# Conditioning sums of a diffusion trunk's merge passes: from TensorE to GpSimd, and the convolution taps of a projection pair in two groups

## The chip, the cores and the metric

The kernel runs on one core of a Trainium2 chip. The metric is the device time of one execution in microseconds (us), the median of several. TensorE (PE in the profile) multiplies matrices, VectorE (DVE), ScalarE (ACT) and GpSimd (POOL) work elementwise, and SyncE (SP) issues most of the transfers. Every engine runs its own queue in order; engines wait for each other with semaphores (`wait_ge`, `then_inc`).

## The reference

One layer of a hybrid trunk over 1024 latent tokens of width 1024. What touches the change is three pieces of it:

```python
sh1, sc1, g1, sh2, sc2, g2 = split(silu(c) @ w_mod + b_mod, 6)      # six vectors of 1024
...
yb = silu(layer_norm(depthwise_conv(a * sigmoid(g), dw_w) + dw_b))   # 31 taps, 512 channels
...
gates = sigmoid(gate_logits)                                         # h @ w_in, 3 x 1024 columns
m = sum_i gates_i * (y_i @ w_branch_i);   x = x + g1 * (m @ w_out)
h2 = rms_norm(x) * (1 + sc2) + sh2;       x = x + g2 * moe(h2)
```

All is float32. `sh1` and `sc1` are made at the kernel's start; the "later conditioning vectors" `g1, sh2, sc2, g2` are wanted only when the gates of the merge are nearly through.

## The kernel before, in words

The change is in the function `branches` (L1922 on). It holds two loops.

**Four projection pairs** (i = 0 to 3) make the convolution's input `a * sigmoid(g)` for four channels of 128. Each pair is seven products on TensorE, in one level of Strassen's scheme: low(w0), high(w0), ws2, ws1, low(w1), ws4, high(w1), of eight matmul records each. GpSimd makes the weight sums ws1, ws2, ws4 of a pair by four 128x512 operations (L2025 to L2030, `conv_weights`). VectorE combines banks: c11 += b, then c22 += a, then c12 += c (L2292, `combine`); high(w1) waits for the combine of c22. Then VectorE writes the gated values (L2323, L2324). Between c11 and c22 it does `TAPS_EARLY[i]` of the convolution's 124 taps (`convolve`, L2304: one scalar_tensor_tensor over 128x1024, both tensors in SBUF, each awaiting the one before): 0, 12, 12, 12.

**Twelve merge passes** (q = 0 to 11; branches a and c in passes 0 to 7, the convolution's branch in 8 to 11). A pass is seven gate products as in a pair (L2072, weights `wg`) and four branch products (L2127). TensorE's order in a pass: low(wg0), high(wg0), ws2, ws1, low(wg1), branch 0, branch 1, high(wg1), ws4, branch 2, branch 3. GpSimd makes the sums of the next pass's weights (`gate_weights`) when both halves are loaded and part 7 is done. ScalarE's order: copy of c11, sigmoid of c11 (after VectorE's combine of c11), copy of c12, copy of c22, and so on; low(wg1) waits for the copy of c12, because it writes the bank that was copied. VectorE's order: combine c11, taps, combine c22, taps, products of branches 0 and 1 (L2333 or L2335 and L2337), taps, combine c12, products of branches 2 and 3, taps. The tap groups of passes 0 to 3 have 7, 2, 5, 8 (`TAPS`). high(wg1) waits for the combine of c22. Passes 4 and 5 have two channel sums on TensorE besides (L2138).

**The later vectors.** `w_mod` comes in 32 tiles of 128 columns ([128, 8, 128], 512 KB), alternately into the two buffers `w_b`. Behind each of the 32 branch products of passes 0 to 7 TensorE runs `more_mod(t)`: it turns tile t-1 (`turn_mod`, L2115: 128x2 output, product with `pick`), then multiplies tile t by silu(c) (`mod_sums`, L252: 16 records in four row groups). ScalarE stores the result in `mod_part` (`store_mod`, L2220). After pass 7's products, VectorE adds the bias and makes `k.mod` and `k.a2` (L2396, L2400).

Of the kernel before, what the change touches and what calls it, by code (L numbers as in the profile page):

```python
# [24 lines left out]
ALU = mybir.AluOpType  # L25
ACT = mybir.ActivationFunctionType
# [1894 lines left out]
def branches(k):  # L1921
# [8 lines left out]
    HK = KD // 2  # L1930
    MERGES, CONV_FROM = 12, 8
    MODS = 4
    TAPS_EARLY = [0, 12, 12, 12]
    TAPS = [(7, 2, 5, 8)] * 4
    with ExitStack() as st:
        s, w = k.brn_signals, k.w_b
# [31 lines left out]
        with nc.Block() as block:  # L1968
            @block.sync
            def _(sp):  # L1970
                def load_gate(q, i):
                    b, p = merge_of(q)
                    sp.dma_start(wg[i][:], w_in_tile(dr, GATES + D * b + P * (2 * p + i))) \
                        .then_inc(s("gate_loaded", i), 16)

                def load_branch(q, i):
                    b, p = merge_of(q)
                    f = P * (2 * p + i)
                    sp.dma_start(wb[i][:], dr["w_branch"][0, b, :, f:f + P].rearrange("(c p) n -> p c n", p=P)) \
                        .then_inc(s("branch_loaded", i), 16)  # L1980

                def load_mod(t):
                    if t < MOD_LATER:
                        if t >= 2:
                            sp.wait_ge(s("mod_used"), t - 1)
                        at = 2 * D + t * P
                        sp.dma_start(w[t % 2][:], dr["w_mod"][0, :, at:at + P].rearrange("(c p) n -> p c n", p=P)) \
                            .then_inc(s("mod_loaded", t % 2), 16)

                for n in range(2, 2 * KB):  # L1990
                    sp.dma_start(w_conv[n], w_in_tile(dr, B_A + BW * (n % 2) + P * (n // 2))) \
                        .then_inc(s("conv_loaded", n), 16)
                for i in range(2):
                    load_gate(0, i)
                    load_branch(0, i)
                sp.wait_ge(s("glu_part"), 7)
                for t in range(2):
                    load_mod(t)
                for q in range(MERGES):
                    if q + 1 < MERGES:  # L2000
                        sp.wait_ge(s("part"), 7 * q + 2)
                        sp.wait_ge(s("summed"), 4 * (q + 1))
                        load_gate(q + 1, 0)
                    for n in range(2):
                        load_mod(4 * q + 2 + n)
                    if q + 1 < MERGES:
                        sp.wait_ge(s("part"), 7 * q + 6)
                        load_gate(q + 1, 1)
                    for n in range(2):
                        load_mod(4 * q + 4 + n)  # L2010
                    if q + 1 < MERGES:
                        sp.wait_ge(s("branches"), 4 * q + 4)
                        for i in range(2):
                            load_branch(q + 1, i)
                sp.dma_start(k.router_w[:], dr["router_w"].rearrange("(c p) n -> p c n", p=P)) \
                    .then_inc(k.pout_signals("router_loaded"), 16)

            @block.gpsimd
            def _(pool):
# [19 lines left out]
                def gate_weights(q):  # L2039
                    if q < MERGES:  # L2040
# [5 lines left out]
                            pool.wait_ge(s("glu_part"), 7 * KB)  # L2046
                        weights(wg[0], wg[1], "summed", q)

                conv_weights(0)
                nc.gpsimd.tensor_tensor(halves(x2), halves(x22), x1, ALU.subtract).then_inc(s("x_summed"), 1)  # L2050
                pool.wait_ge(s("x_summed"), 1)
                nc.gpsimd.tensor_tensor(x4[:, :, :], x21, x2, ALU.subtract).then_inc(s("x_summed"), 1)
                for i in range(1, KB):
                    conv_weights(i)
                for q in range(CONV_FROM + 1):
                    gate_weights(q)
                pool.wait_ge(s("branches"), 4 * CONV_FROM)
                for half, wo in enumerate(k.w_out):
                    pool.dma_start(wo, dr["w_out"][0, :, 512 * half:512 * half + 512]
# [5 lines left out]
            def _(pe):  # L2065
# [38 lines left out]
                    pe.wait_ge(s("x_summed"), 2)  # L2104
                    product(a, high(w1), x4, False).then_inc(s("glu_part"), 1)

                def more_mod(t):
                    pe.wait_ge(s("mod_loaded", t % 2), 16 * (t // 2 + 1))
                    if t:
                        pe.wait_ge(s("mod_part"), t)  # L2110
                        turn_mod(t - 1)
                    mod_sums(nc, k, p_sum[:, 0:P], w[t % 2]).then_inc(s("mod_used"), 1)

                def turn_mod(t):
                    return nc.tensor.matmul(p_mod[:, 2 * t:2 * t + 2], mod_part[t % 2][:, :], k.c("pick")[:, 0:2],  # L2115
                                            start=True, stop=True)

                def branch(q, n, i, half):

                    ys = {0: k.yaT, 1: k.ybT, 2: k.ycT}[merge_of(q)[0]]  # L2120
                    if n < 2:
                        pe.wait_ge(s("branch_loaded", i), 16 * (q + 1))
                    m = 4 * q + n
                    if m >= 2:
                        pe.wait_ge(s("product"), m - 1)
                    for c in range(KB):
                        last = nc.tensor.matmul(p_d[n % 2][:, :], wb[i][:, c, :], ys[:, c, H * half:H * half + H],  # L2127
                                                start=(c == 0), stop=(c == KB - 1))
                    last.then_inc(s("branches"), 1)
                    if m < MOD_LATER:  # L2130
                        more_mod(m)

                def channel_sum(name, half, stored):

# [15 lines left out]
                for q in range(MERGES):  # L2150
# [33 lines left out]
                    branch(q, 3, 0, 1)  # L2184
                    if q in (4, 5):
                        channel_sum(("added", "squares_added")[q - 4], 1, ("mean", "rooted")[q - 4])
                    if q == CONV_FROM - 1:
                        pe.wait_ge(s("mod_part"), MOD_LATER)
                        turn_mod(MOD_LATER - 1).then_inc(s("mod_turned"), 1)
                    if q == CONV_FROM:  # L2190
                        pe.wait_ge(s("mod_ready"), 1)
                        gate_rows(5, 0)
# [5 lines left out]
            def _(act):  # L2198
# [3 lines left out]
                for i in range(KB):  # L2202
# [10 lines left out]
                    nc.scalar.activation(c22, c22, ACT.Sigmoid).then_inc(s("glu_sigmoid"), 1)  # L2213
                    act.wait_ge(s("glu_part"), 7 * i + 7)
                    nc.scalar.activation(c21, a[:, :], ACT.Sigmoid).then_inc(s("glu_sigmoid"), 1)

                def store_mod(t):
                    if t < MOD_LATER:
                        act.wait_ge(s("mod_used"), t + 1)
                        nc.scalar.activation(mod_part[t % 2][:, :], p_sum[:, 0:P], ACT.Copy).then_inc(s("mod_part"), 1)  # L2220

                def store_row(dst, n, half):

# [4 lines left out]
                for q in range(MERGES):  # L2228
# [24 lines left out]
                        nc.scalar.activation(k.ybT[:, :, :], sq, ACT.Sigmoid).then_inc(s("affine_sigmoid"), 1)  # L2253
                    act.wait_ge(s("combined"), 3 * q + 2)
                    nc.scalar.activation(c22, c22, ACT.Sigmoid).then_inc(s("sigmoid"), 1)
                    store_mod(4 * q)
                    store_mod(4 * q + 1)
                    act.wait_ge(s("part"), 7 * q + 6)
                    if q:
                        act.wait_ge(s("product"), 4 * q - 1)  # L2260
                    nc.scalar.activation(c21, a[:, :], ACT.Sigmoid).then_inc(s("sigmoid"), 1)
                    act.wait_ge(s("combined"), 3 * q + 3)
                    nc.scalar.activation(c12, c12, ACT.Sigmoid).then_inc(s("sigmoid"), 1)
                    store_mod(4 * q + 2)
                    for half in range(2):
                        if q == 4:
                            act.wait_ge(s("added_over_channels"), half + 1)
# [2 lines left out]
                        if q == 5:  # L2270
                            act.wait_ge(s("squares_added_over_channels"), half + 1)
                            nc.scalar.activation(root[:, H * half:H * half + H], p_ln[:, :], ACT.Sqrt,
                                                 bias=k.eps[:, 1:2], scale=1.0 / BW).then_inc(s("rooted"), 1)
                        if half == 0:
                            store_mod(4 * q + 3)
                    if q == CONV_FROM:
                        act.wait_ge(s("gate_rows"), 1)
                        for half in range(2):
# [7 lines left out]
            def _(dve):  # L2286
# [22 lines left out]
                for i in range(KB):  # L2309
# [1 line left out]
                    dve.wait_ge(s("glu_copied"), 3 * i + 1)  # L2311
                    dve.wait_ge(s("glu_part"), 7 * i + 2)
                    combine(c11, b, "glu_combined")
                    convolve(done, done + TAPS_EARLY[i])
                    done += TAPS_EARLY[i]
                    dve.wait_ge(s("glu_copied"), 3 * i + 3)
                    dve.wait_ge(s("glu_part"), 7 * i + 5)
                    combine(c22, a, "glu_combined")
# [3 lines left out]
                    dve.wait_ge(s("glu_sigmoid"), 2 * i + 2)  # L2322
                    V.tensor_tensor(y[:, i, PAD + H:PAD + SEQ], c12, c22, ALU.mult).then_inc(s("gated"), 1)  # L2323
                    V.tensor_tensor(y[:, i, PAD:PAD + H], c11, c21, ALU.mult).then_inc(s("gated"), 1)  # L2324

                def add_product(q, n, gate, i, half):

# [26 lines left out]
                for q in range(MERGES):  # L2354
# [14 lines left out]
                    dve.wait_ge(s("copied"), 3 * q + 3)  # L2369
                    dve.wait_ge(s("part"), 7 * q + 5)  # L2370
                    combine(c22, a, "combined")
                    convolve(done, done + slots[1])
                    done += slots[1]
                    add_product(q, 0, c11, 0, 0)
# [15 lines left out]
                    add_product(q, 3, c12, 0, 1)  # L2390
                    convolve(done, done + slots[3])
                    done += slots[3]
                    if q == 7:
                        dve.wait_ge(s("mod_turned"), 1)
                        nb, nw = VEC["b_mod"][0], VEC["norm2_w"][0]
                        V.tensor_tensor(k.mod[:, 2 * KD:, :], p_mod[:, 0:8 * KD].rearrange("p (j m) -> p j m", m=2),  # L2396
                                        k.vec[:, nb + 2 * KD:nb + 6 * KD].unsqueeze(2).to_broadcast([P, 4 * KD, 2]),
                                        ALU.add).then_inc(s("mod_ready"), 1)
                        dve.wait_ge(s("mod_ready"), 1)
                        ch.run(V.scalar_tensor_tensor(k.a2[:, :, :], k.mod[:, 4 * KD:5 * KD, :], 1.0,  # L2400
                                                      k.vec[:, nw:nw + KD].unsqueeze(2).to_broadcast([P, KD, 2]),
                                                      ALU.add, ALU.mult))
                assert done >= K31 * KB


# [666 lines left out]
```

## Time and profile before

| | |
|---|---|
| median of 3 runs (lowest, highest) | 2735.01 us (2734.88, 2738.03) |
| the profiled execution | 2736.47 us |
| its span in the trace | 2734.7 us |
| projection pairs and merge passes (1152 to 1756 in the span) | about 604 us |
| PE busy over the span | 2498.6 us (91%) |

The span is what the trace covers; 1.77 us of the profiled execution lie outside it.

### The profile page before, as it was taken

What the parts mean: (1) busy time and instruction counts of PE and PEld (TensorE: products, weight loads), DVE (VectorE), ACT (ScalarE), POOL (GpSimd) and SP (SyncE); (2) the same over time, 40 slices, a digit from 0 to 9 for tenths busy, and PEclk for the clock granted to TensorE, in tenths of its full rate; (3) what the DMA queues carried; (4) which work ended last, traced back from release to release, by engine and by line L of the source; (5) the groups of instructions that cost most, each with busy time, mean ns of one, the idle gap of its engine ahead of it and who ended that gap; (6) DMA issues with size and microseconds to landing.
All of it is one profiled execution on the core that took longest, in us unless ns stands there. A gap on an engine that the chain in (4) does not pass through costs nothing. (4 is left out here: it accounts for less than half of the span.)

```text
span 2734.7 us, 55915 instructions
## 1 busy us (share of the span) xinstructions
PE 2498.6 (91%) x23017; PEld 1313.4 (48%) x23017; DVE 1304.7 (48%) x2202; ACT 573.6 (21%) x1112; POOL 580.0 (21%) x779
## 2 busy tenths in 40 slices
PE   5999958888999799898999999998699999999996
PEld 3444447777444477643444444454344443343442
DVE  4566655664784488556773321155332232232231
ACT  4333323231221377611111121023000000000000
POOL 0011145553110100121110110000123322232322
PEclk8999968999999899999999999998799999999998
DMA  7011010000100000110333331022859899868633
GB/s 247 26 35 32 0 50 11 20 19 26 54 23 0 16 1 1 38 48 24 93 85 85 99 109 39 24 92 88 321 210 392 334 372 402 311 245 334 210 88 81
DMA packets 198518, 320.25 MB, mean 117 GB/s; under 512 B 13600, under 2 KB 135943, under 8 KB 198119
## 3 DMA queue, kind: packets, MB, share of 16 engines
q1 hardware_dynamic: 183175, 294.11, 29.7%
q0 software_dynamic: 15168, 23.60, 3.9%
q8 instruction: 135, 2.21, 0.3%
q14 instruction: 40, 0.33, 0.0%
HBM read 299.63 MB, written 22.50 MB: 118 GB/s over the span
## 5 line engine op out<-in xcount | busy, mean ns | idle before, releaser
L2881 PE MATMUL p_gate_up<-w_unit,rowsT 128*32 128x512 f32 x4672 | 520.1, 596 | 16.5 <-DVEq L2923 7.9
L2881 PEld LDWEIGHTS p_gate_up<-w_unit,rowsT 128*32 128x32 f32 x4672 | 154.5, 111 | 338.0 <-issue 310.6
L2895 PE MATMUL p_y<-w_unit,hiddenT 128*32 128x256 f32 x4672 | 265.6, 379 | 1.2 <-DVE hiddenT L2937 1.2
L1079 PE MATMUL p_w<-hT,w_c 128*128 128x512 f32 (+1 forms) x640 | 248.7, 550 | 0.0
L2764 DVE STREAM_TRANSPOSE rows_turned<-rows 128x256 f32<-128x256 f32 x74 | 33.0, 445 | 452.0 <-PE p_gate_up L2881 447.2
L2895 PEld LDWEIGHTS p_y<-w_unit,hiddenT 128*32 128x32 f32 x4672 | 154.6, 110 | 129.6 <-issue 42.8
L2918 ACT ACTIVATE sigmoid<-p_gate_up 128x256 f32<-128x256 f32 x73 | 28.1, 385 | 741.9 <-PE p_gate_up L2881 741.9
L1079 PEld LDWEIGHTS p_w<-hT,w_c 128*128 128x128 f32 x640 | 121.5, 190 | 124.9 <-issue 121.6
L2304 DVE SCALAR_TENSOR_TENSOR region<-gated,taps,region 128x1024 f32<-128x1024 f32 x120 | 156.9, 1307 | 3.8
L2850 POOL DMA_INDIRECT sum_rows<-y,rows_to_add x73 | 117.6, 1611 | 154.1 <-DVE y L2945 147.3
L2072 PE MATMUL p_part<-hT,w_gate 128*128 128x512 f32 x288 | 128.1, 594 | 0.0
L942 DVE TENSOR_REDUCE part_max<-p_scores 128x1 f32<-128x512 f32 (+3 forms) x128 | 105.2, 822 | 36.6 <-PE p_scores L806 31.8
L2072 PE MATMUL p_part<-hT,w_sum 128*128 128x512 f32 x256 | 115.1, 592 | 0.0
L2025 POOL TENSOR_TENSOR w_sum<-w_gate 128x512 f32<-128x512 f32 x12 | 15.2, 1268 | 412.6 <-DMA w_gate<-in_w_in 381.1
L806 PE MATMUL p_scores<-region 64*128 64x512 f32 (+1 forms) x384 | 83.1, 568 | 16.2 <-ACT p L885 14.7
L2838 POOL COPY rows_to_gather<-block_rows 128x1 int32 (+1 forms) x74 | 25.1, 340 | 320.9 <-DVE rows_turned L2764 312.7
L830 PE MATMUL p_out<-region,aT 128*128 128x128 f32 x640 | 79.9, 280 | 14.0 <-ACT aT L872 13.7
L1220 DVE SCALAR_TENSOR_TENSOR conv<-raw,head_taps,conv 128x1284 f32<-128x1284 f32 (+1 forms) x48 | 89.0, 1855 | 1.7
L885 ACT ACTIVATE p<-p_scores,minus_max 128x1280 f32<-128x1280 f32 x64 | 84.9, 1329 | 22.4 <-DVE minus_max L947 22.2
L2755 POOL DMA_INDIRECT rows<-xn_rows,rows_to_gather x75 | 75.1, 1001 | 62.6 <-POOL rows_to_gather L2838 57.5
L1180 POOL TENSOR_TENSOR region<-conv,sig 128x1284 f32 (+1 forms) x12 | 33.4, 2780 | 248.1 <-ACT sig L1135 248.1
L2072 PEld LDWEIGHTS p_part<-hT,w_gate 128*128 128x128 f32 x288 | 54.1, 190 | 66.0 <-issue 65.6
(402 smaller groups left out, 3802.4 us busy)
## 6 DMA issues: line engine op xcount, KB each, us to landing
w_unit<-in_w_gate SPq DMA_DIRECT2D x128, 512.0 KB, 15.4
w_unit<-in_w_up SPq DMA_DIRECT2D x128, 512.0 KB, 16.6
w_unit<-in_w_down SPq DMA_DIRECT2D x128, 512.0 KB, 10.1
w_b<-in_w_mod SPq DMA_DIRECT2D x32, 512.0 KB, 3.9
w_gate<-in_w_in SPq DMA_DIRECT2D x24, 512.0 KB, 3.8
region<-in_w_mod SPq DMA_DIRECT2D x4, 2048.0 KB, 12.1
w_c<-in_w_in SPq DMA_DIRECT2D x16, 512.0 KB, 3.8
w_branch<-in_w_branch SPq DMA_DIRECT2D x24, 256.0 KB, 4.5
```

The source lines that it names most:

```text
L806: mm = nc.tensor.matmul(score(m, at, size), k.qT[rows, h, q * P:q * P + P], k.kT[rows, h, at:at + size], start=True, stop=True)
L830: last = nc.tensor.matmul(p_o[:, 0:P], aT[j % 2][:, t * P:(t + 1) * P], k.v[:, t, h * P:(h + 1) * P], start=(t == 0), stop=(t == NKT - 1))
L885: nc.scalar.activation(pm[m][j % (3 - m)][:, :], score(m, 0, TOK), ACT.Exp, bias=nb[:, 2 * (j % 2) + m:2 * (j % 2) + m + 1], scale=SCALE, ...
L942: ch.run(nc.vector.tensor_reduce(to, ap, AX.X, ALU.max))
L1079: last = nc.tensor.matmul(p_w[i % 5][:, 0:size], w[n][:, c, :], k.hT[:, c, at:at + size], start=(c == 0), stop=(c == KD - 1))
L1220: ins = nc.vector.scalar_tensor_tensor(dst, src[:, t:t + size], taps(n)[:, t:t + 1], dst, ALU.mult, ALU.add)
L2072: last = nc.tensor.matmul(out, weights[:, c, :], moving, start=(start and c == 0), stop=(c == HK - 1), skip_group_check=True)
L2304: ch.run(V.scalar_tensor_tensor(o, src, tap, o, ALU.mult, ALU.add))
L2755: k.nc.gpsimd.indirect_dma_start(k.xg[:, :], None, k.dram["xn"].rearrange("t (i n) -> (t i) n", i=4), bass.IndirectOffsetOnAxis(ap=k.row_x ...
L2850: nc.gpsimd.indirect_dma_start(quarters("sums"), bass.IndirectOffsetOnAxis(ap=row_y[:, 0:1], axis=0), y[:, :], None, compute_op=ALU.add).t ...
L2881: last = nc.tensor.matmul(p_gu[part, :].rearrange("p (m c r) -> p m c r", m=2, r=BLK), xT[:, c, :], unit[:, :, j], start=(c == 0), stop=(c ...
L2895: last = nc.tensor.matmul(p_y[part, 0:W], hT[:, c, :], k.ring[u % UNITS][:, c % 2, W * j:W * j + W], start=(c == 0), stop=(c == KD - 1))
```

## The change

1. The multiplication by silu(c) and the sum over the eight row blocks of a `w_mod` tile are made by GpSimd, in place (`mod_tile`): one multiplication of 128x1024 by a broadcast column, additions of 128x512, 128x256 and 128x128. TensorE keeps `turn_mod` alone, now a product with `ones`. ScalarE's 32 copies go.
2. GpSimd's queue has tile 0 behind the pairs' weight sums, and tiles 4q+1 to 4q+4 behind `gate_weights(q)`, ahead of `gate_weights(q+1)`.
3. The transfer of tile t waits for the sum of tile t-2 (`mod_summed`), where it waited for TensorE's.
4. `TAPS_EARLY` becomes pairs: of pairs 1 to 3, seven taps between c11 and c22 and five behind the gated values.
5. `k.mod` and `k.a2` are made in pass 8 behind the combine of c22.

```diff
-    TAPS_EARLY = [0, 12, 12, 12]
+    TAPS_EARLY = [(0, 0), (7, 5), (7, 5), (7, 5)]
...
-                            sp.wait_ge(s("mod_used"), t - 1)
+                            sp.wait_ge(s("mod_summed"), t - 1)
...
+                def mod_tile(t):
+                    if t >= MOD_LATER:
+                        return
+                    x, part = w[t % 2], mod_part[t % 2]
+                    pool.wait_ge(s("mod_loaded", t % 2), 16 * (t // 2 + 1))
+                    nc.gpsimd.tensor_tensor(x[:, :, :], x[:, :, :], k.silu_c[:, :, 0:1].to_broadcast([P, KD, P]),
+                                            ALU.mult).then_inc(s("mod_steps"), 1)
+                    for n, wide in enumerate((4, 2, 1)):
+                        pool.wait_ge(s("mod_steps"), 3 * t + n + 1)
+                        low, high = x[:, 0:wide, :], x[:, wide:2 * wide, :]
+                        if wide > 1:
+                            nc.gpsimd.tensor_tensor(low, low, high, ALU.add).then_inc(s("mod_steps"), 1)
+                    if t >= 2:
+                        pool.wait_ge(s("mod_used"), t - 1)
+                    nc.gpsimd.tensor_tensor(part[:, :], x[:, 0, :], x[:, 1, :], ALU.add).then_inc(s("mod_summed"), 1)
...
                 for i in range(1, KB):
                     conv_weights(i)
+                mod_tile(0)
                 for q in range(CONV_FROM + 1):
                     gate_weights(q)
+                    for t in range(4 * q + 1, 4 * q + 5):
+                        mod_tile(t)
...
-                def more_mod(t):
-                    pe.wait_ge(s("mod_loaded", t % 2), 16 * (t // 2 + 1))
-                    if t:
-                        pe.wait_ge(s("mod_part"), t)
-                        turn_mod(t - 1)
-                    mod_sums(nc, k, p_sum[:, 0:P], w[t % 2]).then_inc(s("mod_used"), 1)
-
                 def turn_mod(t):
-                    return nc.tensor.matmul(p_mod[:, 2 * t:2 * t + 2], mod_part[t % 2][:, :], k.c("pick")[:, 0:2],
-                                            start=True, stop=True)
+                    pe.wait_ge(s("mod_summed"), t + 1)
+                    nc.tensor.matmul(p_mod[:, 2 * t:2 * t + 2], mod_part[t % 2][:, :], k.c("ones")[:, 0:2], start=True,
+                                     stop=True).then_inc(s("mod_used"), 1)
...
                     if m < MOD_LATER:
-                        more_mod(m)
+                        turn_mod(m)
...
-                    convolve(done, done + TAPS_EARLY[i])
-                    done += TAPS_EARLY[i]
+                    convolve(done, done + TAPS_EARLY[i][0])
+                    done += TAPS_EARLY[i][0]
...
                     V.tensor_tensor(y[:, i, PAD:PAD + H], c11, c21, ALU.mult).then_inc(s("gated"), 1)
+                    convolve(done, done + TAPS_EARLY[i][1])
+                    done += TAPS_EARLY[i][1]
```

Left out above: the calls of `store_mod` and the last turn behind pass 7 are removed, and the block that makes `k.mod` and `k.a2` moves from the end of pass 7 to pass 8.

## Rows read from the trace of the kernel before

**Rows 1.** The page: busy time, share of the span and instructions of each engine.
```profile
PE 2498.6 (91%) x23017; PEld 1313.4 (48%) x23017; DVE 1304.7 (48%) x2202; ACT 573.6 (21%) x1112; POOL 580.0 (21%) x779
```
**Rows 2.** Windows, stretches of passes 1 and 4: PE, PEld, DVE, ACT, POOL, clock, DMA.
```profile
1290.00:1340.00 50.00, 50.00 (x211) 23.42 (x210) 37.82 (x36) 5.83 (x13) 5.03 (x4) 1.00 0.33 94
1440.00:1490.00 50.00, 50.00 (x182) 23.26 (x181) 19.44 (x17) 7.69 (x15) 5.03 (x4) 1.00 0.31 85
```
**Rows 3.** Waits in the projection pairs: us in total, times, longest.
```profile
PE p_part L2072 <- DVE sum_logits L2292: 12.6, 3, 5.5
```
**Rows 4.** Timeline of PE, projection pairs: start, us, what [idle before <-releaser].
```profile
1204.19 6.77 PE L2072 MATMUL p_part<-x_sum,region 128*128 128x512 f32 x8 [3.97 <-DVE sum_logits L2292]
1210.80 7.03 PE L2072 MATMUL p_part<-hT,region 128*128 128x512 f32 x16
...
1237.06 5.71 PE L2072 MATMUL p_part<-x_sum,region 128*128 128x512 f32 x8 [5.50 <-DVE sum_logits L2292]
...
1266.45 3.70 PE L2072 MATMUL p_part<-x_sum,region 128*128 128x512 f32 x8 [3.09 <-DVE sum_logits L2292]
1269.99 5.31 PE L2072 MATMUL p_part<-hT,w_gate 128*128 128x512 f32 x12
```
**Rows 5.** Timeline of PE, merge passes 2, 7 to 8, and 10 to 11.
```profile
1352.40 7.13 PE L2072 MATMUL p_part<-hT,w_gate 128*128 128x512 f32 x16
...
1366.24 3.60 PE L2072 MATMUL p_part<-hT,w_gate 128*128 128x512 f32 x8
...
1393.72 6.70 PE L2072 MATMUL p_part<-hT,w_gate 128*128 128x512 f32 x15
...
1604.20 0.38 PE L2115 MATMUL p_w<-const,mod_part 128*128 128x2 f32 x2 [0.40 <-ACT mod_part L2220]
1604.44 7.11 PE L2072 MATMUL p_part<-hT,w_gate 128*128 128x512 f32 x16
...
1683.63 7.03 PE L2072 MATMUL p_part<-hT,w_gate 128*128 128x512 f32 x16
...
1721.40 7.03 PE L2072 MATMUL p_part<-hT,w_gate 128*128 128x512 f32 x16
```
**Rows 6.** Groups of POOL's instructions by form: count, busy us, mean ns, idle.
```profile
L1180 POOL TENSOR_TENSOR region<-conv,sig 128x1024 f32 x4 | 9.4, 2345 | 136.8 <-ACT sig L1135 136.8
L1381 POOL TENSOR_TENSOR state<-state,exp_total 128x512 f32<-128x512 f32 x18 | 18.7, 1040 | 11.4 <-PE p_d L1544 10.6
L2025 POOL TENSOR_TENSOR w_sum<-w_gate 128x512 f32<-128x512 f32 x12 | 15.2, 1268 | 412.6 <-DMA w_gate<-in_w_in 381.1 <-PE p_part L2072 31.6
L1386 POOL TENSOR_TENSOR lt_join<-decay,beta 64x256 f32<-64x256 f32 x20 | 12.2, 608 | 0.9
L1372 POOL TENSOR_TENSOR masked<-lt,const 128x128 f32<-128x128 f32 x100 | 45.5, 478 | 22.3 <-issue 15.0 <-PE p_a L1557 6.3
```
**Rows 7.** Source L2304 (taps), passes 0 to 3, then pair 2: ns min/median/max.
```profile
L2304 DVE SCALAR_TENSOR_TENSOR region<-gated,taps,region x73: 1274/1285/1286, 1295.6 to 1439.9; 128x1024 f32<-128x1024 f32 x73
...
L2304 DVE SCALAR_TENSOR_TENSOR region<-gated,taps,region x12: 1279/1285/2335, 1218.5 to 1234.1; 128x1024 f32<-128x1024 f32 x12
```
**Rows 8.** Timeline of POOL and DVE in pairs 1 and 2.
```profile
1201.25 2.17 DVE L2304 SCALAR_TENSOR_TENSOR region<-gated,taps,region 128x1024 f32<-128x1024 f32 x1
1202.41 2.13 POOL L2027 TENSOR_TENSOR w_sum<-w_sum,region 128x512 f32<-128x512 f32 x1
...
1218.54 17.74 DVE L2304 SCALAR_TENSOR_TENSOR region<-gated,taps,region 128x1024 f32<-128x1024 f32 x12
```
**Rows 9.** Timeline of DVE and ACT: pass 0's gated values, pass 2's chain.
```profile
1272.07 1.75 DVE L2324 TENSOR_TENSOR gated<-g1b 128x512 f32<-128x512 f32 x1
...
1353.33 10.53 DVE L2304 SCALAR_TENSOR_TENSOR region<-gated,taps,region 128x1024 f32<-128x1024 f32 x8
1363.89 0.69 DVE L2292 TENSOR_TENSOR g1b<-g1b,p_part 128x512 f32<-128x512 f32 x1
1364.61 0.63 ACT L2236 ACTIVATE g1b<-g1b 128x512 f32<-128x512 f32 x1 [7.87 <-DVE g1b L2292]
1365.15 0.58 ACT L2200 ACTIVATE sum_logits<-p_part 128x512 f32<-128x512 f32 x1
```
**Rows 10.** The page's DMA issues: KB each, median us to landing.
```profile
w_b<-in_w_mod SPq DMA_DIRECT2D x32, 512.0 KB, 3.9
```

More of the change, by code:

```diff
@@ L2186, in _ @@
                         channel_sum(("added", "squares_added")[q - 4], 1, ("mean", "rooted")[q - 4])
-                    if q == CONV_FROM - 1:
-                        pe.wait_ge(s("mod_part"), MOD_LATER)
-                        turn_mod(MOD_LATER - 1).then_inc(s("mod_turned"), 1)
                     if q == CONV_FROM:
@@ L2215, in _ @@
                     nc.scalar.activation(c21, a[:, :], ACT.Sigmoid).then_inc(s("glu_sigmoid"), 1)
[L2217 to L2220, printed above, removed]
                 def store_row(dst, n, half):
@@ L2255, in _ @@
                     nc.scalar.activation(c22, c22, ACT.Sigmoid).then_inc(s("sigmoid"), 1)
-                    store_mod(4 * q)
-                    store_mod(4 * q + 1)
                     act.wait_ge(s("part"), 7 * q + 6)
@@ L2263, in _ @@
                     nc.scalar.activation(c12, c12, ACT.Sigmoid).then_inc(s("sigmoid"), 1)
-                    store_mod(4 * q + 2)
                     for half in range(2):
@@ L2273, in _ @@
                                                  bias=k.eps[:, 1:2], scale=1.0 / BW).then_inc(s("rooted"), 1)
-                        if half == 0:
-                            store_mod(4 * q + 3)
                     if q == CONV_FROM:
@@ L2371, in _ @@
                     combine(c22, a, "combined")
+                    if q == CONV_FROM:
+                        dve.wait_ge(s("mod_used"), MOD_LATER)
+                        nb, nw = VEC["b_mod"][0], VEC["norm2_w"][0]
+                        V.tensor_tensor(k.mod[:, 2 * KD:, :], p_mod[:, 0:8 * KD].rearrange("p (j m) -> p j m", m=2),
+                                        k.vec[:, nb + 2 * KD:nb + 6 * KD].unsqueeze(2).to_broadcast([P, 4 * KD, 2]),
+                                        ALU.add).then_inc(s("mod_ready"), 1)
+                        dve.wait_ge(s("mod_ready"), 1)
+                        ch.run(V.scalar_tensor_tensor(k.a2[:, :, :], k.mod[:, 4 * KD:5 * KD, :], 1.0,
+                                                      k.vec[:, nw:nw + KD].unsqueeze(2).to_broadcast([P, KD, 2]),
+                                                      ALU.add, ALU.mult))
                     convolve(done, done + slots[1])
@@ L2392, in _ @@
                     done += slots[3]
[L2393 to L2402, printed above, removed]
                 assert done >= K31 * KB
```

## The prediction

> **What bounds the kernel now.** I read the page first: TensorE is busy 91% of the span, no other engine half of it [rows 1]. Then the windows over the merge passes: TensorE has no gap and its full clock, and VectorE is busy 37.8 of 50 us where the taps run and 19.4 where they are done, GpSimd 5.0 [rows 2]. So in passes 0 to 7 TensorE sets the time, record behind record, and VectorE has about a fifth to spare while it has taps. Then the waits of the projection pairs: TensorE stands still three times for VectorE's combine of c22, 12.6 us together [rows 3]. The timeline shows what such a stop costs behind itself: eight records that take 3.43 us at full clock (1204.19 to 1210.80 and 1237.06 to 1242.60, against 1266.45 to 1269.99) take 6.61 us after a stop of 3.97 us, 5.54 after 5.50, and 3.54 after 3.09 [rows 4]. A stop near 4 us or more costs some 2.7 us more (mean of 3.2 and 2.1), one of 3 us nothing. Last, the taps themselves, because the change puts much work on GpSimd beside them.
>
> **What TensorE saves.** Pass 2 lasts 1393.72 - 1352.40 = 41.32 us; a pass without tiles 1721.40 - 1683.63 = 37.77 us, which is 11 groups of 3.43 us [rows 5]. A tile costs TensorE 3.55/4 = 0.89 us. The last turn stands alone: 1604.44 - 1604.20 = 0.24 us [rows 5]. What stays is 4 x 0.24 us, so an undisturbed pass becomes 38.73 us, 2.6 us less, 21 us over eight passes. Passes 4 and 5 hold 1.7 us of channel sums each besides (four groups of 0.43 us). The 32 copies of ScalarE cost nothing before and give nothing. Undisturbed, an after-pass has its marks at: low(wg1) 13.7 us from its start, high(wg1) 24.5, end 38.7.
>
> **What a tile costs on GpSimd.** The addition of 128x512 takes 1.27 us, 128x128 takes 0.48, between them 128x256 about 0.74 (0.61 for 64x256). The multiplication by a broadcast column isn't there at 1024: a broadcast 128x512 takes 1.04, an unbroadcast one 1.27 and an unbroadcast 1024 2.35 [rows 6]. It lies between 1.9 (twice 1.04, less the 0.19 by which 2.35 is under twice 1.27) and 2.35; I take 1.9, the same operand form. A tile is 4.4 us, with gaps 4.7; four tiles and the weight sums are about 24 us of a pass of 39. GpSimd alone would keep up.
>
> **What it costs VectorE.** In passes 0 to 3 no tap lies beside GpSimd work today: 73 taps, none over 1.286 us. In pair 2, where weight sums fall among the taps, one takes 2.335 [rows 7]; in pair 1 one takes 2.17 beside an addition of GpSimd that itself takes 2.13 where it takes 1.27 alone, and the 12 taps of pair 2 take 17.74 us [rows 8] against 15.7 at the 1.315 us from tap to tap that eight show in 10.53 [rows 9]. The two take turns: while GpSimd has work, every tap waits for one operation, by 0.88 to 1.05 us for one of 1.27, that is its duration less 0.39 to 0.22. I take 0.39, what a second in a row shows. Operation by operation a tile then delays four taps by 1.5 + 0.88 + 0.35 + 0.1 = 2.8 us (bounds: 2.8, and 3.9 with the multiplication at 2.35 and 0.22 off). Against nothing speaks that both sides of each pair are stretched.
>
> The Trainium skill (SBUF — State Buffer, Who interferes with whom) says that a VectorE instruction with two SBUF inputs contends with a GpSimd one that reads SBUF, and that the second to issue blocks until the first is done. The trace agrees, with the 2.17 beside the 2.13; by the rule taken whole, at GpSimd's full 1.27 us an operation, the sum below would be some 17 us higher.
>
> **The walk.** Pairs: high(w1) of pairs 1 and 2 no longer waits, since seven taps end 6.6 us earlier than twelve; that gives 3.97 + 3.2 and 5.50 + 2.1 us, with start-up 15.7 us or so. Pair 3: the five taps behind pair 2's gated values lie beside tile 0, so c11 comes 5 us late, then seven taps (9.2 us); c22 is ready about 2.5 us after TensorE wants it, against 3.1 before. Pass 0 starts 16.0 us earlier, at 1254.0 (bounds 12.5 if this stop costs the clock too, 18.4 if it is none).
>
> Pass 0, from its start: gated values end at 3.8, as today (1269.99 to 1273.82) [rows 4, 9]. Five taps (6.1 us, the first a cheap one) with one weight sum and tile 1 among them (3.7) end at 13.6. Here is the wait that the change makes: low(wg1) follows c11 by 1.85 us, through ScalarE's sigmoid and the copy of c12 that is queued behind it: c11 at 1363.89, copy done at 1365.73, low(wg1) at 1366.24 [rows 5, 9]. So the slack there is 0.5 us in pass 2 today. In pass 0, low(wg1) comes at 15.5, 1.7 late. Seven taps with tiles 2 and 3 (9.2 + 5.5) put the end of c22 at 29.7, high(wg1) 3.5 later than it then is wanted. With half a clock drop (1.5) pass 0 takes 38.7 + 5.2 + 1.5 = 45.4.
>
> Pass 1: the products of branch 3 end at 0.65. Eight taps are 10.5 us; GpSimd in that time does 2.5 weight sums (2.2), tile 5 (2.8) and the first of tile 6 (1.7), 6.7 us of delay. c11 starts at 17.9, low(wg1) at 19.75, 6.0 late; 25.0 us of TensorE's work follow, and 2.7 for the clock: 47.45. The seven taps with the rest of tile 6 and tile 7 end c22 at 32.6; high(wg1) is wanted at 33.2, so it adds nothing. Pass 2 has 0.75 more (branch c's additions in the pass before stand ahead of the taps): 48.2. Pass 3: 47.45. Pass 4 inherits eight taps: 48.2 + 1.7 = 49.9. Passes 5 to 7 have no taps: 40.4, 38.7, 38.7; VectorE's half-idle time covers them, and if that cover is gone it is some 2 us each. Sum 356.2 us, against 1604.44 - 1269.99 = 334.45: +21.8. With the pairs -16.0, net +5.8.
>
> The rest costs nothing: the transfers (3.9 us [rows 10]) of the tiles 4q+2 and 4q+3 land before GpSimd is free; tile 4q+4 is issued behind part 6, lands 4.4 us later, is summed in 4.7 beside VectorE's waits for branches 2 and 3, and the weight sums behind it have ws2 ready about 1 us into the next pass, wanted at 6.9. That cover is 5.9 us; past it TensorE stops at ws2. k.mod and k.a2 in pass 8 (0.4 us) lie well ahead of the gate rows at its end. From pass 8 on nothing differs. The profiled 2736.5 becomes 2742.2; the median of the runs lies 1.5 lower, so I predict 2741.
>
> **The rivals.**
> - A: a contended tap loses less than taken, the turns not being strict over many microseconds. The place is the eight taps ahead of c11. The trace has the turns only for two or three operations in a row [rows 8], for it; the two stretched taps and their sum speak against. It is steep, for stops under 3 us cost no clock: with half the delay (3.35 us) passes 0 to 4 take 39.3, 41.4, 42.1, 41.4, 43.8, in all 326 us, -8.7, pairs -17.5: -26, 2709. With none, 313 - 334 - 18.4 = -40, 2695. It decides for "faster" where the 6.7 us are under about 4.5.
> - B: the dear end. Multiplication 2.35, 0.22 off: 8.6 us in the window, 1.9 more in four passes, some 4 in pass 0 and the pairs, 2 for clocks at 3.2: +14, 2755.
> - C: GpSimd, itself stretched, falls behind: tile 4q+4 comes past the 5.9 us, and ws2 stops TensorE a second time. At 3 us over in each of four passes with their clock it is +23, 2764. Against it: GpSimd is free when the tile lands.
> - D: the sums leave TensorE but a pass doesn't shorten, if the turn alone costs as much as 0.42 (two full weight steps): +6 on the forecast; against it stands 0.24.
>
> **How the numbers follow.** A change under 0.2% (5.5 us) can't be told from none here. The forecast stands on that line. Chances: forecast 0.50 (own range 2732 to 2750), A 0.25, B with D 0.15, C 0.10. A is faster; of the forecast 0.05 is faster, 0.20 same, 0.25 slower; B, C and D are slower: faster 0.30, same 0.20, slower 0.50. The range runs from 2706, half the delay of A, to 2760, beyond B; outside lie a part of A and most of C.
>
> **What would show it.** Right: pass 0 starts near 1254; taps of 2.2 us and more in passes 0 to 3 with a total of taps some 45 us up; TensorE waits for ScalarE's copy at low(wg1), 6 us in passes 1 to 4, with the clock down behind; passes 0 to 4 of 45 to 50 us, 5 to 7 of 39 to 40; the turn at 0.24. Wrong: taps that stay at 1.285 us beside GpSimd (A), GpSimd's tile over 6 us in pass 5 (B), a wait at ws2 for w_sum (C), or a clock that stays up through the stops.

## The result, and the profile after

The changed kernel takes 2751.03 us (median of 5, 2749.96 to 2752.76) against 2735.01 us: ratio 1.0055, 95% interval 1.0041 to 1.0070, so 0.4 to 0.7% slower. Forecast were 2741 us, a range of 2706 to 2760, and slower as the likeliest sign. The direction and the mechanism were as forecast; the size was not: 6 us more were forecast and 16 measured.

The page of the profile after, the busy line and three groups (columns as in the rows of before):

```profile
PE 2492.3 (91%) x22505; PEld 1306.2 (48%) x22505; DVE 1362.3 (50%) x2202; ACT 564.8 (21%) x1080; POOL 779.5 (28%) x907
...
L2304 DVE SCALAR_TENSOR_TENSOR region<-gated,taps,region 128x1024 f32<-128x1024 f32 x120 | 200.9, 1675 | 3.7
...
L2060 POOL TENSOR_TENSOR w_b<-w_b 128x512 f32<-128x512 f32 x64 | 90.1, 1408 | 5.0
L2054 POOL TENSOR_TENSOR w_b<-w_b,silu_c 128x1024 f32<-128x1024 f32 x32 | 74.7, 2336 | 54.7 <-DMA w_b<-in_w_mod 54.7
```

TensorE is busy 6.3 us less than before [rows 1] although 21 us of sums left it. In the stages from the pairs to pass 7 it is busy 11.7 us less (426.3 in place of 438.0); the 9 us that are missing there are the half clock behind its stops, more of it than before. The other 5.8 us lie ahead of the pairs, where no instruction changed. VectorE has 57.6 us more with the same 2202 instructions; 44.0 of them are in the 120 scalar_tensor_tensor taps, 1675 ns each on average, where the kernel before had 1307.

Where each stage went, from the starts of its first products in the timeline of PE (us; the forecast is the walk's):

| stage | before | forecast | after |
|---|---|---|---|
| projection pairs | 117.6 | 101.6 | 103.9 |
| pass 0 | 41.1 | 45.4 | 45.1 |
| pass 1 | 41.3 | 47.45 | 47.0 |
| pass 2 | 41.3 | 48.2 | 48.9 |
| pass 3 | 41.3 | 47.45 | 46.8 |
| pass 4 | 43.1 | 49.9 | 53.0 |
| passes 5 to 7 | 126.3 | 117.8 | 117.6 |
| pairs and passes 0 to 7 | 452.1 | 457.8 | 462.2 |

The pass that the forecast walked through, pass 1, in the timeline of PE:

```profile
1305.49 7.11 PE L2091 MATMUL p_part<-hT,w_gate 128*128 128x512 f32 x16
1312.44 3.60 PE L2091 MATMUL p_part<-region,w_sum 128*128 128x512 f32 x8
1315.87 3.60 PE L2091 MATMUL p_part<-hT,w_sum 128*128 128x512 f32 x8
1324.55 6.67 PE L2091 MATMUL p_part<-hT,w_gate 128*128 128x512 f32 x8 [5.08 <-ACT sum_logits L2210]
1331.06 3.60 PE L2140 MATMUL p_part<-oT,w_branch 128*128 128x512 f32 x8
1334.49 0.28 PE L2128 MATMUL p_w<-const,mod_part 128*128 128x2 f32 x2
1334.63 3.68 PE L2140 MATMUL p_part<-oT,w_branch 128*128 128x512 f32 x8
```

low(wg1) starts 19.06 us into the pass, for ScalarE's copy, and its eight records then take 6.51 us (1324.55 to 1331.06) in place of 3.43. What stood ahead of it, in the timeline of DVE, POOL and ACT:

```profile
1306.16 16.47 DVE L2304 SCALAR_TENSOR_TENSOR region<-gated,taps,region 128x1024 f32<-128x1024 f32 x8
1306.89 2.13 POOL L2027 TENSOR_TENSOR w_sum<-w_sum,w_gate 128x512 f32<-128x512 f32 x1
...
1313.40 2.89 POOL L2054 TENSOR_TENSOR w_b<-w_b,silu_c 128x1024 f32<-128x1024 f32 x1
...
1316.37 3.79 POOL L2060 TENSOR_TENSOR w_b<-w_b 128x512 f32<-128x512 f32 x2
1320.23 1.31 POOL L2063 TENSOR_TENSOR mod_part<-w_b 128x128 f32<-128x128 f32 x1
1321.51 2.89 POOL L2054 TENSOR_TENSOR w_b<-w_b,silu_c 128x1024 f32<-128x1024 f32 x1
...
1322.66 0.69 DVE L2292 TENSOR_TENSOR g1b<-g1b,p_part 128x512 f32<-128x512 f32 x1
1323.27 7.40 DVE L2304 SCALAR_TENSOR_TENSOR region<-gated,taps,region 128x1024 f32<-128x1024 f32 x4
1323.38 0.63 ACT L2241 ACTIVATE g1b<-g1b 128x512 f32<-128x512 f32 x1 [13.58 <-DVE g1b L2292]
1323.92 1.07 ACT L2210 ACTIVATE sum_logits<-p_part 128x512 f32<-128x512 f32 x2
...
1334.91 1.48 POOL L2063 TENSOR_TENSOR mod_part<-w_b 128x128 f32<-128x128 f32 x1 [6.65 <-PE p_w L2128]
```

The reader sees the same eight taps as in [rows 9], 16.47 us for 10.53, with GpSimd's operations between them, each of which is stretched too (2.89 for the multiplication, 1.31 for the smallest); then the combine of c11, the sigmoid, the copy. The last line shows what the forecast had not: GpSimd held 6.65 us by TensorE's turn. The waits after, total, times, longest:

```profile
POOL mod_part L2063 <- PE p_w L2128: 45.5, 8, 9.4
...
PE p_part L2091 <- ACT sum_logits L2210: 30.2, 5, 9.4
...
PE p_part L2091 <- DVE sum_logits L2292: 4.7, 2, 2.7
```

30.2 us of stops at low(wg1), none of which were there before, and 4.7 at high(wg1) and high(w1), where 12.6 were [rows 3]. What a tile costs GpSimd, by the tile w_b (ns min/median/max):

```profile
L2054 POOL TENSOR_TENSOR w_b<-w_b,silu_c x32: 1905/1914/2893, 1233.7 to 1601.7; 128x1024 f32<-128x1024 f32 x32
```

The broadcast multiplication alone takes 1.91 us, as estimated from [rows 6].

Stages before the pairs have no changed instruction, yet the pairs start at 1156.6 in this execution and at 1152.4 in the one before. TensorE is busy 5.8 us longer ahead of the pairs in the same work (1007.5 against 1001.8), and over 300 to 600 us its granted clock is 0.84, before 0.86. In the nine experiments' profiles this start lies between 1150.7 and 1159.4, so it is put down to scatter, which isn't shown for the other four runs; the stages compared here are counted from it. By the table they are 10.2 us longer, a little under the 11 to 19 us of the interval. The two profiled executions are 14.5 us apart: these 10.2, the 4.2 ahead of the pairs, and 0.1 behind pass 7.

### The profile page after: what moved, and what is told of

It is laid out like the page before. It is cut to its first block and busy times, and to the rows that moved or that the text cites. A ratio compares the mean times of both kernels' runs of the same rounds, so it can differ in the third digit from the quotient of the medians.

```text
span 2749.2 us, 54984 instructions
## 1 busy us (share of the span) xinstructions
PE 2492.3 (91%) x22505; PEld 1306.2 (48%) x22505; DVE 1362.3 (50%) x2202; ACT 564.8 (21%) x1080; POOL 779.5 (28%) x907
## 5 line engine op out<-in xcount | busy, mean ns | idle before, releaser
L2304 DVE SCALAR_TENSOR_TENSOR region<-gated,taps,region 128x1024 f32<-128x1024 f32 x120 | 200.9, 1675 | 3.7
L2091 PE MATMUL p_part<-hT,w_gate 128*128 128x512 f32 x288 | 139.0, 636 | 30.2 <-ACT sum_logits L2210 30.2
L2852 POOL DMA_INDIRECT sum_rows<-y,rows_to_add x73 | 117.6, 1611 | 151.9 <-DVE y L2947 145.1
L806 PE MATMUL p_scores<-region 64*128 64x512 f32 (+1 forms) x384 | 82.9, 567 | 16.3 <-ACT p L885 14.8
L2060 POOL TENSOR_TENSOR w_b<-w_b 128x512 f32<-128x512 f32 x64 | 90.1, 1408 | 5.0
L2054 POOL TENSOR_TENSOR w_b<-w_b,silu_c 128x1024 f32<-128x1024 f32 x32 | 74.7, 2336 | 54.7 <-DMA w_b<-in_w_mod 54.7
```

The costliest lines, as they stand in the source:

```text
L806: mm = nc.tensor.matmul(score(m, at, size), k.qT[rows, h, q * P:q * P + P], k.kT[rows, h, at:at + size], start=True, stop=True)
L2060: nc.gpsimd.tensor_tensor(low, low, high, ALU.add).then_inc(s("mod_steps"), 1)
L2091: last = nc.tensor.matmul(out, weights[:, c, :], moving, start=(start and c == 0), stop=(c == HK - 1), skip_group_check=True)
L2304: ch.run(V.scalar_tensor_tensor(o, src, tap, o, ALU.mult, ALU.add))
L2852: nc.gpsimd.indirect_dma_start(quarters("sums"), bass.IndirectOffsetOnAxis(ap=row_y[:, 0:1], axis=0), y[:, :], None, compute_op=ALU.add).t ...
```

## The experiments

Ratios are against the kernel before in runs on the same chip.

**e1, the taps of the pairs alone** (on the kernel before).

```diff
-    TAPS_EARLY = [0, 12, 12, 12]
+    TAPS_EARLY = [(0, 0), (7, 5), (7, 5), (7, 5)]
```

> The kernel before with the taps of the projection pairs as in the changed kernel (7 between c11 and c22, 5 behind the gated values); the sums stay on TensorE. My theory: high(w1) waits in no pair, the pairs lose 12.6 us of stops and 5.3 us of half clock, and the five taps ahead of pass 0 cost nothing since no tile lies beside them: about 18 us less, 2717. Rival: the saving is given back in pass 0, because the five taps push c11 and c22: 2725 to 2735.

Measured 2717.17 us, ratio 0.9934 (0.9915 to 0.9952): 18 us less. The pairs take 99.2 us in place of 117.6 and passes 0 to 7 stay as they were. The timeline of PE at pair 3's end has no stop:

```profile
1244.03 3.60 PE L2072 MATMUL p_part<-hT,w_sum 128*128 128x512 f32 x8
1247.47 3.60 PE L2072 MATMUL p_part<-x_sum,region 128*128 128x512 f32 x8
1250.90 4.45 PE L2072 MATMUL p_part<-hT,w_gate 128*128 128x512 f32 x10
```

So this half of the change is a gain by itself, and without tiles nothing is given back in pass 0.

**e2, the sums alone** (the changed kernel with the old taps).

```diff
-    TAPS_EARLY = [(0, 0), (7, 5), (7, 5), (7, 5)]
+    TAPS_EARLY = [(0, 0), (12, 0), (12, 0), (12, 0)]
```

> The changed kernel with the taps of the pairs as before (12 between c11 and c22, none behind). My theory: tile 0 beside twelve taps makes pair 3's stop 6 us with the clock down behind (+5), pass 0 is 5 us shorter than in the changed kernel, passes 1 to 4 stay 47 to 53 us and 5 to 7 at 38.7 with the channel sums: +22 to +26 against before, 2757 to 2761. Rival: the five taps behind the gated values are what starts the lateness, and without them the passes run at 39 to 41 us: 2720 to 2735.

Measured 2754.16 us, ratio 1.0059 (1.0040 to 1.0077), about 16 us more. Passes 1 to 4 take 46.9, 48.2, 47.2 and 53.0 us, so the rival falls: the lateness needs no taps behind the gated values. My number was high by 5, because I had tile 0 beside the taps. In the timelines of POOL and DVE tile 0 runs 1245.67 to 1250.3 and the first tap of pair 3 starts at 1257.27. They never meet, the pairs take 117.5 as before, and pass 0 takes 38.6.

**e3, GpSimd only writes.**

```diff
-                    nc.gpsimd.tensor_tensor(x[:, :, :], x[:, :, :], k.silu_c[:, :, 0:1].to_broadcast([P, KD, P]),
-                                            ALU.mult).then_inc(s("mod_steps"), 1)
...
-                    nc.gpsimd.tensor_tensor(part[:, :], x[:, 0, :], x[:, 1, :], ALU.add).then_inc(s("mod_summed"), 1)
+                    for wide in (8, 8, 4, 4, 2):
+                        fill(x[:, 0:wide, :])
...
+                    fill(x[:, 0:2, :])
+                    fill(part[:, :], "mod_summed")
```

`fill` is a memset that waits for the one before it.

> The changed kernel with every GpSimd operation of a tile replaced by memsets of about the same total time, which read nothing; the sums are left out, so g1, sh2, sc2 and g2 come out without their product. Queue, semaphores, loads and turns are as in the changed kernel. My theory (taps and reading GpSimd operations take turns): taps beside tiles stay at 1.29 us, only the weight sums still cost about 1.5 us at low(wg1), passes 1 to 4 take about 40 us: 2700 to 2708. Rival (the waits of the queues, not the reads, make the time): passes stay at 45 to 50 us, 2745 to 2752.

Measured 2697.99 us. The router sees other values, and the experts run 4544 matmuls of the gate and up products in place of 4672; from pass 8 on this kernel takes 1119.8 us in place of 1130.4. So the stages are compared: passes 0 to 4 take 208.4 us, in the changed kernel 240.8, in the kernel before 208.2. The eight taps of pass 1 in the timelines of POOL and DVE:

```profile
1291.86 2.25 POOL L2028 TENSOR_TENSOR w_gate<-w_gate,w_gate 128x512 f32<-128x512 f32 x1
1294.19 2.13 POOL L2030 TENSOR_TENSOR w_sum<-w_gate,w_sum 128x512 f32<-128x512 f32 x1
1296.26 3.92 POOL L2053 MEMSET w_b<- 128x1024 f32 x6
...
1289.50 13.18 DVE L2307 SCALAR_TENSOR_TENSOR region<-gated,taps,region 128x1024 f32<-128x1024 f32 x8
```

The three weight sums that still read cost 2.66 us over the 10.52 of eight free taps, the memsets beside the other taps nothing. The memsets are as long a busy stretch as a tile (4.1 us against 4.4), with the same waits, loads and turns; so 32 us of passes 0 to 4 are the meeting of taps with the tiles' operations, and the waits of the queues alone are worth none of them. Passes 1 to 4 take 40.7, 44.8, 40.9 and 43.4, where I expected about 40. Over undisturbed passes (4 x 38.7 and 40.4) 13 us are left: the weight sums now queue behind a tile that waits for its load, and so lie beside the eight taps. In pass 2 this stops TensorE for 2.79 us at low(wg1), with 3.1 us of half clock behind it.

**e4, the turns one place earlier**, so that GpSimd isn't held by them.

```diff
                     product(b, high(wg[0]), x21, True).then_inc(s("part"), 1)
+                    if 4 * q < MOD_LATER:
+                        turn_mod(4 * q)
...
-                    if m < MOD_LATER:
-                        turn_mod(m)
+                    if n < 3 and m + 1 < MOD_LATER:
+                        turn_mod(m + 1)
```

> The changed kernel with each turn one place earlier (tile 4q behind the product high(wg0), tiles 4q+1 to 4q+3 behind branches 0 to 2), so that GpSimd's last addition of tile 4q+2 no longer waits 6 to 9 us for TensorE's turn of tile 4q at branch 0. Theory 1 (this wait, which the prediction left out, is what makes passes 2 and 4 dearer than the walk said, by pushing tiles beside the five taps and the products): passes 2 and 4 fall by 2 and 3 us, 2744 to 2747. Theory 2 (the contended operations only move from the five taps into the seven, ahead of c22): same within 2 us, 2750 to 2753.

Measured 2749.73 us, ratio 1.0048 (1.0035 to 1.0061): the same as the changed kernel within the intervals. Passes 2 and 4 take 50.5 and 53.0, in the changed kernel 48.9 and 53.0. The wait is gone and its work meets taps elsewhere; the timeline of DVE in pass 3:

```profile
1420.30 14.20 DVE L2306 SCALAR_TENSOR_TENSOR region<-gated,taps,region 128x1024 f32<-128x1024 f32 x7
...
1440.67 8.10 DVE L2306 SCALAR_TENSOR_TENSOR region<-gated,taps,region 128x1024 f32<-128x1024 f32 x5
```

The seven taps cost 14.20 us, in the changed kernel 11.36, and the five behind them 8.10 in both. Theory 1 falls, theory 2 stands.

**e5, ScalarE's copies ahead of its sigmoid.**

```diff
-                    act.wait_ge(s("combined"), 3 * q + 1)
-                    nc.scalar.activation(c11, c11, ACT.Sigmoid).then_inc(s("sigmoid"), 1)
                     act.wait_ge(s("part"), 7 * q + 3)
...
                     copy(c22, c, "copied")
+                    act.wait_ge(s("combined"), 3 * q + 1)
+                    nc.scalar.activation(c11, c11, ACT.Sigmoid).then_inc(s("sigmoid"), 1)
```

> The changed kernel with ScalarE's copies of c12 and c22 ahead of the sigmoid of c11, so that low(wg1) no longer waits for VectorE's combine of c11 through ScalarE's queue. My theory (VectorE with its stretched taps is the bound; the queue only decides where TensorE stops): the stops move from low(wg1) to high(wg1), where c22 is 8 us late, passes 1 to 4 last 46 to 53 us: 2748 to 2756, same as the changed kernel. Rival (the queue order makes the loss): passes near 41 us, 2725 to 2733.

Measured 2744.86 us, ratio 1.0032 (1.0020 to 1.0045), 3 us under the range that I gave. Timeline of PE, pass 1:

```profile
1318.06 3.60 PE L2091 MATMUL p_part<-hT,w_gate 128*128 128x512 f32 x8
...
1336.34 5.81 PE L2091 MATMUL p_part<-x_sum,w_gate 128*128 128x512 f32 x8 [7.47 <-DVE sum_logits L2292]
```

low(wg1) goes in its turn and high(wg1) waits 7.47 us instead. Passes 0 to 3 last 47.4, 48.4, 50.7, 48.6, no less than in the changed kernel: there VectorE is the bound. Pass 4, with no taps ahead of c22, falls from 53.0 to 42.1, so in pass 4 the queue order did make the loss.

**e6, the tiles late**, 6, 5, 6, 5, 6, 4 in passes 4 to 9 (loads, turns and GpSimd's tiles by one list), `k.mod` in pass 10.

```diff
-                    for t in range(4 * q + 1, 4 * q + 5):
+                    for t in range(mods_at(q, 0), mods_at(q + 1, 0)):
                         mod_tile(t)
```

> The changed kernel with the 32 tiles in passes 4 to 9 (6, 5, 6, 5, 6, 4 a pass) behind the last taps; k.mod is made in pass 10, the gate rows in passes 10 and 11. My theory: no tap meets a tile, passes 0 to 3 are 37.8 us, pass 4 about 40.9, pass 5 40.7, passes 6 to 9 about 39, 1.8 us of gate rows come bare at the end, pairs 99.2: about 39 us less than before, 2696 (2693 to 2702). Rival: without taps the other two-input operations of VectorE (centring, scaling, additions of passes 4 to 9) meet 5 to 6 tiles a pass and stop TensorE there, 5 us and more in each: 2720 to 2735.

Measured 2706.46 us, ratio 0.9888 (0.9866 to 0.9910), ten more than expected. Passes 0 to 3 take 37.8, 37.8, 38.3, 37.8 and passes 5 to 9 40.6, 39.5, 39.2, 39.7, 38.7, as computed; pass 4 takes 50.1 in place of 40.9. The timelines of DVE and POOL show that I had forgotten where pass 3's last taps lie:

```profile
1405.61 16.19 DVE L2308 SCALAR_TENSOR_TENSOR region<-gated,taps,region 128x1024 f32<-128x1024 f32 x8
...
1407.42 3.79 POOL L2063 TENSOR_TENSOR w_b<-w_b 128x512 f32<-128x512 f32 x2
1411.29 1.32 POOL L2066 TENSOR_TENSOR mod_part<-w_b 128x128 f32<-128x128 f32 x1
1412.57 2.89 POOL L2057 TENSOR_TENSOR w_b<-w_b,silu_c 128x1024 f32<-128x1024 f32 x1
```

They also give the cleanest price: eight taps beside two tiles and nothing else (the second ends at 1420.72), (16.19 - 10.52)/2 = 2.84 us a tile. The prediction had 2.8.

**e7, two tiles a pass** in passes 0 to 3, four in 4 to 9 (`MODS = [2, 2, 2, 2, 4, 4, 4, 4, 4, 4]`).

> As e6 with 2 tiles in each of passes 0 to 3 and 4 in each of 4 to 9: a dose between the changed kernel and e6. My theory (a tile costs VectorE 2.8 us beside taps, slack at low(wg1) about 2 us, a stop under some 3 us costs little clock): passes 0 to 3 take 39 to 43 us, total 2708 to 2718. Rival (proportional cost, half-way between e6 and the changed kernel): about 2723. Rival (any tile beside taps costs the whole, because of the clock): passes 45 to 47 us, 2730 or more.

Measured 2730.32 us, ratio 0.9970 (0.9955 to 0.9985). Passes 0 to 3 take 44.8, 42.2, 44.8, 43.5. Against e6 half the tiles cost 175.3 - 151.6 = 23.7 us in these passes, all of them 36.2 (187.8 - 151.6): more than half. My range and the proportional rival missed; the third rival's total (2730 or more) was met, but not by its passes of 45 to 47 us. The first two tiles of a pass are the ones beside the eight taps ahead of c11 (15.65 us in pass 1), so e7 takes little off the wait at low(wg1); pass 4 still takes 49.9.

**e8, e6 with GpSimd waiting in pass 4 for the last taps** (`MODS = [0, 0, 0, 0, 4, 6, 6, 5, 6, 5]`).

```diff
                     gate_weights(q)
+                    if q == 4:
+                        pool.wait_ge(s("combined"), 3 * q + 1)
```

> As e6, with the tiles as 4, 6, 6, 5, 6, 5 in passes 4 to 9 and GpSimd waiting in pass 4 for the combine of c11, which stands behind the last eight taps. My theory (e6 missed its mark only because two tiles lay beside the eight taps of pass 3 that VectorE does in pass 4): pass 4 falls from 50.1 to about 41 us, in all some 39 us under before, 2695 to 2700. Rival (the large additions of pass 4 pay as much beside the tiles): pass 4 at 46 to 50, 2704 to 2708.

Measured 2699.62 us, ratio 0.9856 (0.9833 to 0.9879), 39 us less than before. Pass 4 takes 41.1 us and TensorE has one stop of 0.27 us there:

```profile
1415.63 3.70 PE L2097 MATMUL p_part<-hT,w_gate 128*128 128x512 f32 x8 [0.27 <-ACT sum_logits L2216]
```

It is the fastest of the kernels that compute all that the reference asks (e3 leaves the sums out).

**e9, e7 with the tiles of passes 0 to 4 behind the combine of c11** (the same wait with `q <= 4`).

> As e7 (2 tiles in each of passes 0 to 3, 4 in each of 4 to 9), but in passes 0 to 4 GpSimd waits for the combine of c11 before the tiles, so that they lie beside the seven taps ahead of c22 and not beside the eight ahead of c11. Theory 1 (the place decides: c11 has about 1 us of slack, c22 some 3): low(wg1) never waits, c22 is 2 us late, passes 0 to 3 about 41.5 us, pass 4 about 41.5, in all 2706 to 2713. Theory 2 (the number of contended operations decides, wherever they lie): passes 43 to 45, 2725 to 2731, as e7.

Measured 2717.18 us, ratio 0.9917 (0.9896 to 0.9938), 14 us better than e7 with the same tiles, and between the two theories' ranges. Passes 0 to 4 take 43.0, 40.5, 44.8, 42.7, 42.3. The timeline of DVE in pass 1 shows the trade:

```profile
1294.65 10.52 DVE L2310 SCALAR_TENSOR_TENSOR region<-gated,taps,region 128x1024 f32<-128x1024 f32 x8
...
1305.81 8.00 DVE L2310 SCALAR_TENSOR_TENSOR region<-gated,taps,region 128x1024 f32<-128x1024 f32 x4
...
1326.19 9.23 DVE L2310 SCALAR_TENSOR_TENSOR region<-gated,taps,region 128x1024 f32<-128x1024 f32 x5
```

The eight taps are free, the seven pay, and the five pay as well, since the weight sums now start beside them. Both theories were partly wrong: the place counts, mostly through pass 4 (49.9 to 42.3), and in passes 0 to 3 the number counts too (175.3 to 171.0).

## Why the prediction was right, and where it was small

**TensorE's saving.** Forecast were 0.24 us for a turn and 38.73 us for an undisturbed pass: passes 6 and 7 take 38.58 and 38.66, which over the 37.77 of a pass without tiles is 0.2 us a turn. Right.

**A tile on GpSimd and beside taps.** 1.91 us for the multiplication, 2.84 us of delay a tile (e6). Right, and by e3 the cause is the taking of turns, not GpSimd's time or its waits: four taps that start beside memsets take 5.24 us there (from 1303.32), as four free ones do (4 x 1.315 = 5.26). The memsets leave out the arithmetic together with the reading. Against the arithmetic speaks that VectorE's combine of c11, which has one input in PSUM, keeps its 0.69 us in pass 1 (1322.66) while GpSimd's multiplication is running until 1324.40. The Trainium skill (SBUF — State Buffer, Who interferes with whom) has the rule: a VectorE instruction with two SBUF inputs contends with a GpSimd one that reads SBUF, not with one that only writes it. The trace of e3 agrees.

**The wait at low(wg1).** c11 started 17.2 us into pass 1 (forecast 17.9), low(wg1) at 19.1 (19.75), and passes 0 to 3 came out within 0.7 us of the walk. Part of that is luck: in pass 1 the eight taps were delayed by 5.9 us where 6.7 were forecast, and the half clock took 3.1 us where 2.7 were. By e5 the wait is not the cause of the loss in these passes: without this queue order the stop stands at high(wg1), as the walk's near tie of the two marks (32.6 against 33.2) implied.

**Terms that were mis-sized.** Of the 10 us between forecast and measurement, 4.4 lie in the stages of the walk; 4.2 lie, in the two profiled executions, ahead of the pairs, where nothing changed. Two terms were too small, by 5.4 us together; passes 0 to 3 and 5 to 7 give 1.0 back.
- Pass 4, forecast 49.9, measured 53.0. The step was the cover of tile 4q+4 by "VectorE's waits for branches 2 and 3". In pass 3 VectorE wasn't waiting: the five taps and the additions met tile 16 and the weight sums, as the timeline of DVE after shows.

```profile
1439.42 8.10 DVE L2304 SCALAR_TENSOR_TENSOR region<-gated,taps,region 128x1024 f32<-128x1024 f32 x5
...
1448.87 1.13 DVE L2339 TENSOR_TENSOR region<-region 128x512 f32<-128x512 f32 x1
...
1450.76 1.33 DVE L2339 TENSOR_TENSOR region<-region 128x512 f32<-128x512 f32 x1
1452.13 17.55 DVE L2304 SCALAR_TENSOR_TENSOR region<-gated,taps,region 128x1024 f32<-128x1024 f32 x8
```

The eight taps start 3.9 us into pass 4, forecast 1.4, and take 17.55.
- The pairs, forecast 101.6, measured 103.9. The stop of pair 3 was 2.72 us, as forecast near 2.5, but it cost the clock as well: the eight records behind it take 5.23 us (1255.17 to 1260.40), 1.8 more than at full clock, while the stop of 3.09 us before was followed by 3.54 [rows 4]. So the steps "one of 3 us nothing" and rival A's "stops under 3 us cost no clock" failed here. Another 0.6 us is in the stops of pairs 1 and 2: the prediction's own terms add up to 14.8 us and it took 15.7 with start-up, where the rows give 15.1.

```profile
1255.17 5.40 PE L2091 MATMUL p_part<-x_sum,region 128*128 128x512 f32 x8 [2.72 <-DVE sum_logits L2292]
1260.40 7.03 PE L2091 MATMUL p_part<-hT,w_gate 128*128 128x512 f32 x16
```

Left out of the walk altogether was GpSimd's wait for the turn two tiles back (45.5 us in 8 waits). It happened to cost nothing here: without it, in e4, the passes are no shorter.

**The rivals.** A (a tap loses less) fell with e6's 2.84. Its arithmetic for half the delay wasn't tested by e7, whose eight taps still lose 5.1 us; e3, where they lose 2.66 in pass 1, has 40.7 there, near A's 41.4. B had the total nearly right by another way, its prices (2.35 us, 0.22 off) were not the real ones. C didn't occur: no stop at ws2. D fell with 38.6 us a pass.

The balance by halves: the taps' grouping alone gives 18 us (e1), the sums on GpSimd alone cost 16 (e2), and on top of the grouping they cost 28 (by the stages) to 33 (by the ratios), with TensorE's 0.65 us a tile already credited. So the halves don't add: with the tiles there, the grouping wins only 6.8 us in the stages from the pairs to pass 7 (469.0 in e2, 462.2 in the changed kernel). The pairs become 13.7 us shorter, and pass 0 gives 6.5 back (38.6 against 45.1). Moved behind the last taps (e8) the same sums are worth 21 us more than e1, the whole of that credit.

## What to carry to other kernels

GpSimd's idle time was not free time here while VectorE ran two-input operations on SBUF: count every reading GpSimd operation into VectorE's queue, by the rows of this case at its duration less 0.2 to 0.4 us, then ask whether VectorE still meets the marks that TensorE waits for. Find those marks through every queue between, ScalarE's order included, and remember that the taps issued last in a pass run in the next. Moved work belongs into stages where VectorE has few such operations and time to spare; here the same sums, with the same grouping of taps, in passes 4 to 9 instead of 0 to 7, turn +16 us into -39.

## What the runs showed of the hardware that I had not expected

A stop of TensorE of 2.7 us was followed by 1.8 us of loss to half clock in the changed kernel, one of 3.1 us before by 0.1. In pass 0 a stop of 2.5 us cost 0.1 and one of 2.0 us cost 1.8; one of 5.1 us (pass 1) cost 3.1, one of 8.1 (pass 2) 2.0 and one of 9.4 (pass 4) 2.9. The granted clock was 0.72 over 1255 to 1261 and 0.53 over 1324 to 1331, where 1.00 is 2.4 GHz and 0.5 is 1.2 GHz. The price of a stop was thus between 0.1 and 3.2 us and not ordered by its length; what sets it was not settled.
